# The 16-to-32 level of a triangular inverse, moved from TensorE to VectorE

### What does this kernel compute?

```
def gated_delta_chunked(q, k, v, g, beta, S0):
    ...
    low = jnp.where(strict, jnp.einsum('nbhid,nbhjd->nbhij', kb, kc) * decay, 0.0)
    amat = low + jnp.eye(c, dtype=low.dtype)
    rhs = jnp.concatenate([vc * bc[..., None], kb * jnp.exp(G)[..., None]], axis=-1)
    sol = lax.linalg.triangular_solve(amat, rhs, left_side=True, lower=True, unit_diagonal=True)
    u, w = sol[..., :dv], sol[..., dv:]
    ...
    def step(S, inp):
        u_i, w_i, qk_i, qd_i, kd_i, gl_i = inp
        v_new = u_i - jnp.einsum('bhcd,bhde->bhce', w_i, S)
        o = jnp.einsum('bhcd,bhde->bhce', qd_i, S) + jnp.einsum('bhij,bhje->bhie', qk_i, v_new)
        S = S * gl_i[..., None, None] + jnp.einsum('bhcd,bhce->bhde', kd_i, v_new)
        return S, o
```

### Which lines change?

The 16-to-32 level is no longer made per group of tiles by TensorE (steps `W`, `R` and `P` with b = 16, with their three VectorE steps). The new `base32` makes it for a whole head at once: two 16x16 by 16x16 products for each of the 64 pairs of blocks. A pair is spread over two partitions, each with half of the rows. Operands come by DMA: the blocks off the diagonal from `NTd` into `CT32`, and the inverted blocks out to a new DRAM tensor `RXd` and back into `XA` and `XB32`. The result goes to `RFd` and `PFd` with four small DMAs, before `RBM` and `PBM` are loaded. The scratch `T32` lies over `UB`, `RR`, `RT` and `TMB`. The planner's durations of the level steps that are left are changed too: 32 W from 0.5 to 0.62, 32 R from 0.28 to 0.37, 32 P from 0.5 to 0.62, and both of level 64 from 0.5 to 0.61.

```diff
-LEVELS = (16, 32, 64)
+LEVELS = (32, 64)
...
+    p.add(S, ('rxo', u), 0.4, r, [(V, ('base16', u, 3))])
...
+    w = [(S, ('rxo', u), 2.5)]
+    if u:
+        w.append((S, ('ryo', u - 1), 4.0))
+    p.add(S, ('xab', u), 0.8, r, w)
+    for i in range(4):
+        w = [(V, ('base32', u, i - 1))] if i else [(S, ('xab', u), 3.0), (S, ('rpo', u), 4.0), (S, ('ub', u), 3.5)]
+        p.add(V, ('base32', u, i), (2.4, 2.4, 2.4, 1.5)[i], r + 2, w)
+    p.add(S, ('ryo', u), 1.25, r, [(V, ('base32', u, 3)), (S, ('rpo', u))])
...
+    CT32 = Region(ct_at, 1024).take("ct32", 256)
...
-    WM = M.take("wm", 512)
+    XA, XB32, ZB32 = M.take("xa32", 256), M.take("xb32", 128), M.take("zb32", 128)
...
+    T32 = Region(M.at, 4096).take("t32", 1024)
     UB, RR, RT, TMB = (M.take(n, 256) for n in ("ub", "rr", "rt", "tmb"))
...
-                if b == 16:
+                if b == 32:
...
                     pe.wait_ge(*C.at('gram', u, tg))
-                    mm4p(('lv', u, tg, b, 'W'), nt, [even(x, 16) for x in rb], 128, 64)
-                    return
...
-                if b == 16:
-                    pe.wait_ge(*C.at('pb', u, tg))
-                else:
-                    pe.wait_ge(*C.at('lv', u, tg, lvprev(u, tg, b), 'P'))
-                if b == 16:
-                    mm4p(('lv', u, tg, b, 'R'), [x[:, 0:96] for x in pb], [even(x[:, 0:96], 16) for x in wm], 96, 48)
-                else:
-                    mm4p(('lv', u, tg, b, 'R'), [x[:, 32:64] for x in pb], [x[:, 0:32] for x in wn], 32, 32)
-            elif b == 16:
...
-                mm4p(('lv', u, tg, b, 'P'), [x[:, 0:112] for x in wm], [odd(x, 16) for x in pb], 112, 64)
...
+        def base32(u, i):
+            t_ = part(T32, 0, (256, 4), (16, 16), (1, 16))
+            if i < 2:
+                if i == 0:
+                    for ev in ('xab_in', 'ct_in', 'r_out', 'p_out'):
+                        dve.wait_ge(*C.at(ev, u))
+                    dve.wait_ge(*C.at('rt', u))
+                    if u:
+                        dve.wait_ge(*C.at('py_out', u - 1))
+                else:
+                    dve.wait_ge(*C.at('z32', 0, u))
+                tt(t_, part(XB32, 64 * i, (16, 4), (0, 16), (1, 16)), part(CT32, 0, (0, 4), (16, 16), (1, 16)), ALU.mult, 'zx32', i, u)
+                dve.wait_ge(*C.at('zx32', i, u))
+                done(dve.tensor_reduce(part(ZB32, 64 * i, (16, 4), (1, 16)), t_, AX.X, ALU.add), 'z32', i, u)
+                if i:
+                    dve.wait_ge(*C.at('z32', 1, u))
+                    done(dve.tensor_scalar(ZB32, ZB32, -1.0, None, ALU.mult), 'z32n', u)
+                return
+            n = 16 if i == 2 else 8
+            t_ = part(T32, 0, (8 * n, 8), (n, 8), (1, n))
+            dve.wait_ge(*C.at(*(('z32n', u) if i == 2 else ('y32_', u))))
+            o = 16 - n
+            tt(t_, part(ZB32, o, (16, 8), (0, 8), (1, n)), part(XA, 16 * o + 8 * (i - 2), (0, 8), (1, 8), (16, n)), ALU.mult,
+               'yx32', i, u)
+            dve.wait_ge(*C.at('yx32', i, u))
+            done(dve.tensor_reduce(part(XB32, 8 * (i - 2), (16, 8), (1, 8)), t_, AX.X, ALU.add), 'y32' if i == 3 else 'y32_', u)
+            if i == 3:
+                dve.wait_ge(*C.at('y32', u))
+                done(dve.tensor_copy(part(CT32, 0, (8, 16), (1, 8)), part(XB32, 0, (1, 16), (16, 8))), 'yt32', u)
...
-                if b == 16:
-                    if u + tg == 0:
-                        dve.wait_ge(*C.at('wmz'))
-                    tt(part(WM, 0, (128, 4), (32, 4), (1, 16)), part(ps, 0, (64, 4), (16, 4), (1, 16)),
-                       part(NM, 0, (0, 4), (32, 4), (1, 16)), ALU.mult, 'lv', u, tg, b, what)
-                elif b == 32:
+                if b == 32:
...
+                sp.wait_ge(*C.at('y32', u - 1))
+                sp.wait_ge(*C.at('py_out', u - 1))
+            else:
+                sp.wait_ge(*C.at('ps', 'sums'))
+                sp.wait_ge(*C.at('ps', 'tot', 1))
             dma(v3(UB, 16), diag_of(NTd, 128), 'u_in', 'u_in', u)
+            for k in (0, 1):
+                dma(every2(CT32, k, (16, 16), (1, 16)), bass.AP(NTd.tensor, 16, [[4128, 64], [128, 16], [1, 16]]), 'ct_in',
+                    *(('ct_in', u) if k else ('ct_in_', u)))
...
+        def rxo(u):
+            sp.wait_ge(*C.at('inv', u))
+            dma(RXd, RR, 'rx_out', 'rx_out', u)
+
+        def xab(u):
+            sp.wait_ge(*C.at('rx_out', u))
+            if u:
+                sp.wait_ge(*C.at('ry_out', u - 1))
+            for k in (0, 1):
+                dma(every2(XA, k, (1, 256)), bass.AP(RXd.tensor, 0, [[512, 64], [1, 256]]), 'xab_in', 'xa_in', u, k)
+                dma(every2(XB32, k, (1, 128)), bass.AP(RXd.tensor, 256 + 128 * k, [[512, 64], [1, 128]]), 'xab_in', *(('xab_in', u) if k else ('xb_in', u)))
+
+        def ryo(u):
+            sp.wait_ge(*C.at('y32', u))
+            for k in (0, 1):
+                dma(bass.AP(RFd.tensor, 2048 + 1024 * k, [[4128, 64], [128, 8], [1, 16]]),
+                    every2(XB32, k, (16, 8), (1, 16)), 'ry_out', *(('ry_out', u) if k else ('ry_out_', u)))
+            sp.wait_ge(*C.at('yt32', u))
+            for k in (0, 1):
+                dma(bass.AP(PFd.tensor, 16 + 8 * k, [[4128, 64], [128, 16], [1, 8]]),
+                    every2(CT32, k, (8, 16), (1, 8)), 'py_out', *(('py_out', u) if k else ('py_out_', u)))
...
             sp.wait_ge(*C.at('r_out', u))
+            sp.wait_ge(*C.at('ry_out', u))
...
             sp.wait_ge(*C.at('p_out', u))
+            sp.wait_ge(*C.at('py_out', u))
```

More of the change, by code:

```diff
@@ L345, in plan_base @@
     if u:
-        w.append((V, ('base16', u - 1, 3)))
-    p.add(S, ('ub', u), 0.6, r, w)
+        w.append((V, ('base32', u - 1, 3)))
+        w.append((S, ('ryo', u - 1), 4.0))
+    else:
+        w += [(P, ('sums',)), (P, ('tot', 1))]
+    p.add(S, ('ub', u), 1.1, r, w)
     w = [(S, ('ub', u), 3.5)]
@@ L386, in plan_gdn @@
         w = [(A, ('ktq', u, 2 * a + 1, 1)), (A, ('ktq', u, 2 * a, 1))]
+        if u:
+            w += [(A, ('vt', u - 1, 2 * a)), (A, ('vt', u - 1, 2 * a + 1))]
         p.add(A, ('lnk', u, a), 0.6, r, w, table='exp')
@@ L410, in plan_gdn @@
         for tg in (2 * a, 2 * a + 1):
-            w = [(S, ('rpo', u), 4.0)]
+            w = [(S, ('rpo', u), 4.0), (S, ('ryo', u), 4.0)]
             if tg >= 2 or u:
@@ L440, in plan_gdn @@
             for b in LEVELS:
-                w = [(S, ('rbl', u, tg), 4.5), (V, ('nt', u, tg))] if b == 16 else [(V, ('lv', u, tg, b // 2, 'R'))]
+                w = [(S, ('rbl', u, tg), 4.5), (V, ('nt', u, tg))] if b == 32 else [(V, ('lv', u, tg, b // 2, 'R'))]
                 if w_before[u, tg, b]:
                     w.append((P, ('lv', *w_before[u, tg, b], 'P')))
-                elif u + tg == 0:
-                    w.append((L, ('wmz',)))
                 p.add(P, ('lv', u, tg, b, 'W'), LV_PE[b, 'W'], r, w, 'R', (V, ('lv', u, tg, b, 'W')))
@@ L448, in plan_gdn @@
                 p.add(V, ('lv', u, tg, b, 'W'), LV_DVE[b, 'W'], r, w)
-                pb = [(S, ('pbl', u, tg), 4.5)] if b == 16 else [(V, ('lv', u, tg, b // 2, 'P'))]
+                pb = [(S, ('pbl', u, tg), 4.5)] if b == 32 else [(V, ('lv', u, tg, b // 2, 'P'))]
                 if b < 64:
@@ L650, in plan_start @@
     p.add(L, ('wab',), 2.4, r, [(S, ('norm', 5))])
-    p.add(L, ('wmz',), 0.6, r, [(P, ('nwt',))])
     p.add(S, ('zeros',), 0.3, r, [(S, ('norm', 13))])
@@ L872 @@
             for u in range(8) for tg in range(4) for b in LEVELS}
-LV_PE = {(16, 'W'): 0.6, (16, 'R'): 0.72, (16, 'P'): 0.85, (32, 'W'): 0.5, (32, 'R'): 0.28, (32, 'P'): 0.5,
-         (64, 'W'): 0.5, (64, 'P'): 0.5}
+LV_PE = {(16, 'W'): 0.6, (16, 'R'): 0.72, (16, 'P'): 0.85, (32, 'W'): 0.62, (32, 'R'): 0.37, (32, 'P'): 0.62,
+         (64, 'W'): 0.61, (64, 'P'): 0.61}
 LV_DVE = {(16, 'W'): 0.45, (16, 'R'): 0.36, (16, 'P'): 0.43, (32, 'W'): 0.6, (32, 'R'): 0.28, (32, 'P'): 0.6,
@@ L995, in build @@
     RFd = nc.dram_tensor("RFd", [16 * PITCH], F32).ap()
-    PFd = nc.dram_tensor("PFd", [16 * PITCH], F32).ap()
+    PFd = nc.dram_tensor("PFd", [24 * PITCH], F32).ap()
+    RXd = nc.dram_tensor("RXd", [128, 256], F32).ap()
     GRd = nc.dram_tensor("GRd", [24, 2048], F32).ap()
@@ L1013, in part, with every2 @@
         return bass.AP(ap.tensor, ap.offset + at, [list(ap.ap[0])] + [list(x) for x in dims])
+    def every2(ap, k, *dims):
+        step = ap.ap[0][0]
+        return bass.AP(ap.tensor, ap.offset + k * step, [[2 * step, 64]] + [list(x) for x in dims])
     w_in_v = w_in.rearrange("(kc p) c -> p kc c", p=128)
@@ L1056, in build @@
     late_at = Z.at
+    ct_at = Z.at
     ONES = Z.take("ones", 128)
+    Z.at += 512
+    CT32 = Region(ct_at, 1024).take("ct32", 256)
     MASKT = {'p': Z.take("maskt_p", 128), 's': Z.take("maskt_s", 128)}
-    NM = Z.take("nm", 128)
     WN = Z.take("wn", 256)
@@ L1283, in bc @@
         return ap.to_broadcast([128] + list(shape))
-    def lvprev(u, tg, b):
-        return {32: 16, 64: 32}[b]
```

(63 more changed lines are left out.)

### Where does the old version spend its time?

How to read it: one execution, slowest core, us unless ns; L and a number is a source line. 1 busy time by engine, 2 the same in 40 slices (tenths; PEclk the granted TensorE clock), 3 DMA queues, 4 the chain that set the end, 5 groups by cost and what they waited for, 6 DMA issues and landing times.

```text
span 2819.9 us, 56970 instructions; the slowest of 8 cores (2791.8 to 2819.9 us)
## 1 busy us (share of the span) xinstructions
PE 2605.0 (92%) x19219; PEld 1741.3 (62%) x19219; DVE 1426.0 (51%) x3070; ACT 899.8 (32%) x2359; POOL 397.3 (14%) x343
## 2 busy tenths in 40 slices
PE   5789989999999989898688899999999999999997
PEld 3568877887887867677555645544544445444543
DVE  4666656666666557767554424244324431443135
ACT  5754645556555444534421202100000000000004
POOL 3112111111111111201022100110111011101102
PEclk8899999999999999999677899999999999999999
DMA  9544334344344365634575874836864586458643
GB/s 207 145 91 78 58 69 77 60 79 77 64 76 79 43 69 49 74 48 71 117 206 152 200 160 83 124 39 70 90 75 39 68 90 75 41 65 90 75 45 135
DMA packets 517029, 250.42 MB, mean 89 GB/s; under 512 B 364265, under 2 KB 488069, under 8 KB 513034
## 3 DMA queue, kind: packets, MB, share of 16 engines
q0 software_dynamic: 307152, 105.00, 34.7%
q1 hardware_dynamic: 209454, 140.73, 20.5%
q10 hardware_dynamic: 144, 1.05, 0.1%
HBM read 302.02 MB, written 49.71 MB: 125 GB/s over the span
## 4 chain that ended last, share of the span: by engine, by line
PE 80%; DVE 6%; DMA 5%; issue 3%; ACT 3%; SPq 1%; POOL 1%; DVEq 0%; ACTq 0%; POOLq 0%
PE pb L1372 13%; PE pb L1816 12%; PE pb L1812 12%; PE pb L1825 12%; PE pb L1324 5%; PE pb L1791 4%; PE pb L1406 4%; PE pb L1314 3%; PE pb L1308 2%; PE pb L1680 1%; DMA w<-w_in 1%; PE pb L1648 1%; PE pb L1536 1%; PE pb L1542 1%; SPq L3201 1%
## 5 line engine op out<-in xcount | busy, mean ns | idle before, releaser
L1372 PE MATMUL pb<-hT,w 128*128 128x348 bf16 (+1 forms) x2976 | 515.5, 322 | 38.6 <-DVE K L2370 13.6
L1372 PEld LDWEIGHTS pb<-hT,w 128*128 128x128 bf16 x2976 | 291.5, 101 | 186.6 <-issue 44.2
L2367 DVE TENSOR_TENSOR fft<-sil,pb 128x512 bf16<-128x512 f32 x132 | 73.1, 554 | 605.8 <-PE pb L1816 605.8
L1816 PE MATMUL pb<-h2t,wu 128*128 128x512 bf16 (+1 forms) x2112 | 364.7, 326 | 0.0
L1812 PE MATMUL pb<-h2t,wg 128*128 128x512 bf16 (+1 forms) x2112 | 364.7, 326 | 0.0
L2341 ACT ACTIVATE sil<-pb 128x512 f32<-128x512 f32 x132 | 64.7, 490 | 928.9 <-PE pb L1812 928.9
L1825 PE MATMUL pb<-wd,fft 128*128 128x512 bf16 x1584 | 344.0, 379 | 0.9 <-DVE x L2367 0.9
L2367 DVE TENSOR_TENSOR x<-x,pb 128x512 f32<-128x512 f32 x396 | 269.7, 687 | 70.3 <-PE pb L1825 69.8
L1812 PEld LDWEIGHTS pb<-h2t,wg 128*128 128x128 bf16 x2112 | 179.4, 98 | 168.2
L1816 PEld LDWEIGHTS pb<-h2t,wu 128*128 128x128 bf16 x2112 | 178.9, 98 | 166.1
L1825 PEld LDWEIGHTS pb<-wd,fft 128*128 128x128 bf16 x1584 | 154.3, 98 | 185.7 <-issue 1.8
(11 more groups left out here) (394 smaller groups left out, 3837.6 us busy)
## 6 DMA issues: line engine op xcount, KB each, us to landing
w<-w_in POOLq DMA_DIRECT2D x52, 512.0 KB, 7.4
wg<-w_gate POOLq DMA_DIRECT2D x44, 512.0 KB, 7.4
wu<-w_up POOLq DMA_DIRECT2D x44, 512.0 KB, 10.6
wd<-w_down POOLq DMA_DIRECT2D x11, 2048.0 KB, 22.0
xs<-xin SPq DMA_DIRECT2D x17, 1024.0 KB, 7.2
xs<-xin SPq DMA_DIRECT2D x36, 256.0 KB, 3.2
y<-yb SPq DMA_DIRECT2D x9, 1024.0 KB, 4.2
gbc<-GRd SPq DMA_DIRECT2D x32, 256.0 KB, 3.5
```

What stands on the lines that cost most here:

```text
L1372: ins = pe.matmul(b[:, 0:n + 4], W3[:, kc, :], hT3[:, kc, t0:t0 + n + 4], start=(kc == 0), stop=(kc == 15))
L1816: ins = pe.matmul(b[:, 0:n], wu[:, kc, :], H2T3[:, kc, t0:t0 + n], start=(kc == 0), stop=(kc == 15))
L2367: done(dve.tensor_tensor(out, a, b, op), *what)
```

### How fast was the old version?

| what | before |
|---|---|
| median time of three runs | 2826.5 us |
| the profiled execution's own time | 2821.41 us |
| its span on the slowest core | 2819.9 us |
| TensorE busy | 2605.0 us (92%) |
| VectorE busy | 1426.0 us (51%) |
| share of TensorE in the chain that ended last | 80% |
| DMA packets | 517029, of which 364265 are under 512 B |

### What did the forecast say?

The prediction took TensorE to be the limit where the GDN heads run, busy 107.9 of 110 us in a middle stretch. It summed 2826.5 - 71 + 10 + 12 = 2777.5, or about 2777 us, with a range of 2755 to 2815.

### What happened to the run time?

Change in run time: -0.57%.

The changed kernel took 2807.7, 2811.7 and 2812.0 us in three runs, against 2826.2 to 2826.7 us of the kernel before in the same comparison. The ratio is 0.9943, with a 95% interval of 0.9921 to 0.9966, that is 0.6% or 16 us faster. The forecast was 2777 us, in a range of 2755 to 2815, and faster. The time lies in the range and on the forecast side, but the gain is 16 us where 49 were forecast, a third of it. Ratios are turned into microseconds with 2826.5 us as the kernel before.

The account below looks back on a forecast made before the run.

Parts of the forecast that it names:

- the ceiling: TensorE's f32 matmuls of steps W, R and P: 2.22 us per group of tiles, 71 us over 32 groups, the most to gain.
- 9 us a head: VectorE's `base32`: six passes of 1024 elements, two of 512 and some small ones, 72 us in all.
- net addition: VectorE over eight heads: `base32` adds 72 us, three dropped steps save some 40, called 30 us more.
- 12 for TensorE's waits elsewhere: TensorE waits outside the first head and the end of the last: 12 us lost.
- the danger: VectorE pieces of over 1 us can hold up the recurrence's small steps that TensorE waits for.
- the later start: A head's inverse ready about 20 us later, only partly hidden in first head and at end of last: 10 us.
- strongest way to the other side: Each head's longer way through DRAM uncovered by about 10 us, buffers not free: 80 lost against 71 gained, 2835 us.
- The estimate: VectorE pass of 1024 elements in `base32`: 1.2 us, from reductions of 256 (0.42 us) and 64 (0.22 us).

### Why was the prediction wrong?

**The main cause.** The change took 66 us of matmuls off TensorE and put 83 us of cost in their place, and 33 us that came from new planning made the sum a small gain: -66 + 83 - 33 = -16. The 83 us are the price of the products on VectorE, 10.2 us of them in each of eight heads, and most of it is paid through the order of the lists. With the level left out altogether the kernel took 2727 us; with the products gone but all their DMA trips kept, planned anew, 2724 us (a single time); with the products, 2810 us. In steps: leaving the products out of the program, in the changed kernel's lists, gave 28 us, leaving out the trips too gave 2, and planning the lists for the work that was left gave 53.

That the time still fell into the forecast's range was luck. The cost was 61 us above the forecast's, and the 33 us from new planning, which the forecast did not have, brought the time back.

**The removed matmuls were priced rightly.** The prediction read 2.22 us for each of 32 groups of tiles from the chain of work that ended last and called 71 us the ceiling. The kernel before with the changed kernel's planner durations and its ordering edge took 0.9883 of its time, and the changed kernel without its 16-to-32 level 0.9649. The difference is 2.3% or 66 us, give or take some 19 us by an estimate from the intervals of the two ratios. It includes the three VectorE steps that go with each group and the new lists. TensorE was the limit of this stretch, and its time counted almost in full.

**VectorE's new work was sized nearly rightly, its price was not.** The prediction had 9 us a head, and the passes took 10.2 us. Their net addition, estimated at 30 us, was 37 (1426.0 to 1463.4 us busy). The step that failed is the term "12 for TensorE's waits elsewhere". The prediction named the danger, that pieces of over 1 us can hold up the small steps of the recurrence, but it sized it from no row, and took it that an engine with a third of its time free takes 30 us more almost for nothing. That the planner would have to order everything else around the pieces had no term at all. The measured price has two parts.

- In the changed kernel's own lists, leaving out the products alone gave 28 us (0.9943 to 0.9842), and 35 us where neither kernel made the trips (0.9960 to 0.9836). TensorE waited 60 us for the two small VectorE steps of the recurrence, against 28 us before the change, and 36 us with the products left out. At 490.1 us, for one, it had stood idle for 4.2 us, with the 0.34 us step behind the products in VectorE's list.
- The lists themselves cost more. Two kernels without products and trips, one in the changed kernel's lists and one planned for that work, took 2780 and 2727 us; two that keep the trips and lack the products took 2782 and 2724 us, the last a single time. So 53 to 58 us are lost by the order that the planner lays when it has to place 8.7 us of products a head between the other steps. Part of it can be seen: four of the six waits of over 3 us for the small steps (7.5, 6.2, 6.1 and 3.9 us) stand behind older passes of the inverse, which the kernel before makes too. In the same lists without the products they are still there (7.5, 5.8, 6.8 and 3.6 us), and planned anew all waits for the small steps come to 15 us instead of 36. What makes up the rest wasn't traced, and whether smaller pieces, or 10.2 us in the plan instead of 8.7, would cost less was not tried.

**The idle time came back as a lower clock.** The prediction counted only waits. The changed kernel and the one without the level run the same 18451 matmuls, and the first was busy 29.0 us longer with them (2551.9 against 2522.9 us), at a mean granted clock of 0.941 against 0.951. From 175 to 1000 us its granted clock was 0.93 against 0.96, with 90 us of idle time against 45. The matmul of the recurrence's state took 275 ns in the median and 553 at most, near twice that. TensorE stood idle for 6.1 us up to 471.7 us, and from 471.6 to 474.0 us its granted clock was 0.50, the 1.2 GHz level; from 494.7 to 495.3 us it was 1.00, the 2.4 GHz level. The Trainium skill, "TensorE: Matmul & The Clock Gate", section "HAM oscillation — how this bites in real kernels", says that idle gaps drop the array to the lower clock; the trace agrees, with 0.76 us for two matmuls of the state right after that idle time, at 471.7 us, against 0.39 us for two at 494.8 us.

**The DMA trips were free within the noise.** The prediction gave them and the later start 10 us. Without them, in the same lists, the kernel took 2815 against 2810 us, and with the products left out of both, 2780 against 2782 us. The packets rose by 46,474 and nothing waited for them for long: VectorE idled 9.5 us in all for the trip of the inverted blocks. The prediction's strongest way to the other side, a way through DRAM left uncovered by 10 us in each head, had with 80 us about the size of the measured cost, but not its cause.

**The late start of the first head was a small part.** The prediction expected it to be partly hidden. The recurrence did start 31 us later, at 246.0 us. But leaving the level out of the first head alone gave 13 us of the 83, and making it in the first head alone cost 20, in both cases with the products of that head. And two kernels without products, whose recurrences start at 207.3 and 233.0 us, took 2727 and 2724 us, so here a start 26 us later was made up.

**A gain that no row foretold.** The prediction left the diff's new planner durations out of the sum, and one new ordering edge that goes with them (ScalarE's `lnk` step of a head is planned after the last `vt` steps of the head before). Put into the kernel before by themselves they made it 1.2% faster (0.9883, interval 0.9835 to 0.9932), the edge alone 0.8% (0.9921). Set against that kernel, the VectorE level is a loss of 17 us or 0.6% by the middle values. The two intervals just fail to settle the sign: 0.9835 to 0.9932 and 0.9921 to 0.9966 overlap.

### What carries over to other kernels?

Free time of an engine is not free where the limiting engine waits for its small steps: count how long the longest unbroken run in its list becomes, and what stands behind it. Where a scheduler lays the lists, a change has three parts, the work removed, the work added and the new order. Two kinds of kernels tell them apart: the kernel before, planned anew with the same settings, and the new kernel with work left out of the program but not out of the plan. Here the order alone was worth 33 us in one place and 53 to 58 in another, more than the change. Small DMA trips off the critical path cost nothing measurable here, even at 40,000 packets more, so they were the wrong thing to save.

### What did the runs show of the hardware?

A product of VectorE over 1024 f32 elements took 1.22 us where both operands are read with neighbouring elements next to each other (`t<-xb,ct`), and 1.90 us where one operand's innermost step is 16 elements (`t<-zb,xa`); of 512 elements with that step, in 8s, 1.02 us. The estimate had 1.2 us for all of them. The Trainium skill, "SBUF — State Buffer", section "Door 1: The DMA port swizzle", says that reads which cross to a new 16-byte line with every element pay a penalty; the rows agree, by a factor of 1.56 for a product with one such operand, though no run changes the step alone. The same product took as long in the kernel without the DMA trips (1.92 us), so it isn't the traffic of the trips that slows it.
